# Seven chunks of two key tiles ahead of the first layer's last chunk, and a new share of the work between the engines

### What is the reference?

```python
mod = jax.nn.silu(c) @ w_ada + b_ada
shift, scale, gate = jnp.split(mod, 3, axis=-1)
h = rms_norm(x, norm_g) * (1.0 + scale[:, None, :]) + shift[:, None, :]
proj = h @ w_in
# split: x_lru, z_lru, q, k_cmp, v_cmp, k_slc, v_slc, k_win, v_win, gate_logits, z_nsa
h_lru = rg_lru(causal_depthwise_conv(x_lru, conv_w, conv_b), ...)  # 4 taps
y_lru = rms_norm(h_lru, g_out_lru) * jax.nn.silu(z_lru)
# rg_lru: r, i = sigmoid(block products of xc); a = exp(-8 r softplus(-lam))
#         u = sqrt(1 - a*a) * i * xc;  h[t] = a[t] h[t-1] + u[t]
o_nsa = nsa_branches(qh, kc, vc, ks, v_slc, kw, v_win, gate_logits)  # three attentions
y_nsa = rms_norm(o_nsa, g_out_nsa) * jax.nn.silu(z_nsa)
out = jnp.concatenate([y_lru, y_nsa], axis=-1) @ w_out
return x + gate[:, None, :] * out
```

### Which lines change?

The keys' weights are fetched ahead of the last chunk's weights. TensorE multiplies seven of eight chunks of the first two key tiles before the last first-layer chunk; ScalarE copies the turned chunk 7 out of its bank for that. ScalarE now writes the recurrence's input and the newest tap of the convolution, with the bias; VectorE does three taps. The boundary of the sequence is kept by clearing a few columns (`clear_edges`, and one product on GpSimd) in place of a mask on everything. The gates, decays, queries and roots stand in another order, two scans come before the keys' low parts, and the scaling of the masks goes to GpSimd. Of the output's gate a quarter (256 columns) stays on TensorE and three quarters go to VectorE, in six passes over rows. The core of the diff:

```diff
+            if k == KC - 1:
+                sp.wait_ge(x_ss, T)
+                sp.wait_ge(c_mm, 1)
+                sp.wait_ge(h_ready, 3)
+                for n in range(2):
+                    sp.dma_start(kv_raw[n][:].rearrange("p k n -> p (k n)"), w_kv[n]).then_inc(kv_in[n], 16)
             for part in (1, 0):
                 sp.dma_start(ada_w[k % ADA_SLOTS][:, part], ada[k, part]).then_inc(ada_in[k % ADA_SLOTS][part], 16)
             if k >= A_RAW:
...
+        g.wait_ge(h_lo_ready, KC)
+        for e in range(2):
+            rows = slice(e * HD, e * HD + HD)
+            gp.tensor_scalar(bias0[rows, :], bias0[rows, :], 0.5 ** (e + 1), None, ALU.mult).then_inc(bias_ready, 1)
+            gp.tensor_scalar(bias_c[rows, :], bias_c[rows, :], 0.5 ** (e + 1), None, ALU.mult).then_inc(bias_ready, 1)
+
+        g.wait_ge(bias_ready, 4)
+        g.wait_ge(a_ready, 3 * CT)
+        later = lru_d[:, :, OWN:S].rearrange("p c (b s) -> p c b s", s=OWN)[:, :, :, 0]
+        kept = keep[:, OWN - 1:S - 1].rearrange("p (b s) -> p b s", s=OWN)[:, :, 0]
+        link(gp.tensor_tensor(later, later, kept.unsqueeze(1).broadcast_to([P, CT, S // OWN - 1]), ALU.mult))
         g.wait_ge(ix_ready, CT)
-        g.wait_ge(sqrt_ready, 1)
         for ct in range(CT):
+            g.wait_ge(sqrt_ready, ct // 2 + 1)
             gp.tensor_tensor(lru_c[:, ct, :], lru_c[:, ct, :], lru_h[:, ct, :], ALU.mult).then_inc(lru_in, 1)
...
+        act.wait_ge(turned, KC)
+        sc.activation(x_t7[:], bank(B_T[(KC - 1) % 2]), ACT.Copy).then_inc(x_t2_ready, 1)
+
+        def kv_half(n):
             act.wait_ge(kv_in[n], 16)
             for k in range(0, 4, 2):
                 sc.activation(kv_hi[n][:, k:k + 2], kv_raw[n][:, k:k + 2], ACT.Copy).then_inc(kv_hi_ready, 1)
+
+        def lru_out(ct):
+            act.wait_ge(xl_done, ct + 1)
+            sc.activation(lru_x[:, ct, 3:S + 3], bank(B_X[ct]), ACT.Copy).then_inc(lru_x_ready, 1)
+
+        def newest_tap(ct):
+            act.wait_ge(xl_done, ct + 1)
+            sc.activation(lru_h[:, ct, :], bank(B_X[ct]), ACT.Identity, scale=cols_a[:, ct, R_CW + TAPS - 1:R_CW + TAPS],
+                          bias=cols_a[:, ct, R_CB:R_CB + 1]).then_inc(cb_ready, 1)
+
+        kv_half(0)
+        kv_half(1)
+        a_high(KC - 1)
+        h_parts(KC - 1)
+        lru_out(0)
+        lru_out(1)
+        newest_tap(0)
+        newest_tap(1)
+        lru_out(2)
+        lru_out(3)
+        newest_tap(2)
+        newest_tap(3)
         sc.activation(root[:, 5:6], eps[:], ACT.Tanh)
...
         rg_act(0)
+        decay(0)
         rg_act(1)
         tile_out(2)
-        decay(0)
         rg_act(2)
         decay(1)
-
+        rg_act(3)
+        tile_out(3)
+        decay(2)
         act.wait_ge(q_mm, 1)
         sc.activation(q_sqs[:], bank(B_Q)[:, 0:256], ACT.Square).then_inc(q_sqd, 1)
         sc.activation(gates[:].rearrange("p r a -> p (r a)"), bank(B_Q)[:, 256:WQ], ACT.Tanh, scale=0.5).then_inc(g_tanh, 1)
-        tile_out(3)
-        rg_act(3)
-        decay(2)
         decay(3)
...
+        sc.activation(root[:, 5:6], eps[:], ACT.Sqrt)
+        for n in range(2):
+            act.wait_ge(one_less_a2, n + 1)
+            sc.activation(lru_c[:, 2 * n:2 * n + 2], lru_c[:, 2 * n:2 * n + 2], ACT.Sqrt, scale=0.25).then_inc(sqrt_ready, 1)
         z_copy(0)
+        sc.activation(root[:, 6:7], eps[:], ACT.Exp)
         for b in range(2):
             act.wait_ge(kt_mm, b + 1)
             sc.activation(k_st[:, b, 0, :], bank(B_KT[b]), ACT.Identity, scale=gk[:, b:b + 1]).then_inc(k_hi, 1)
         act.wait_ge(qt_mm, 1)
         sc.activation(q_st[:, 0], bank(B_QT)[:, 0:2 * P].rearrange("p (a n) -> p a n", a=2), ACT.Copy).then_inc(q_hi, 1)
-
-
-        sc.activation(root[:, 5:6], eps[:], ACT.Sqrt)
...
+        def clear_edges(ct0):
+
+            dve.wait_ge(lru_x_ready, ct0 + 2)
+            edges = lru_x[:, ct0:ct0 + 2, OWN:S].rearrange("p c (b s) -> p c b s", s=OWN)[:, :, :, 0:3]
+            kept = keep[:, OWN - 3:S - 3].rearrange("p (b s) -> p b s", s=OWN)[:, :, 0:3]
+            link(v.tensor_tensor(edges, edges, kept.unsqueeze(1).broadcast_to([P, 2, S // OWN - 1, 3]), ALU.mult))
...
-            dve.wait_ge(cb_ready, CT)
-            for i in range(TAPS):
+            dve.wait_ge(cb_ready, ct0 + 2)
+            for i in range(TAPS - 1):
                 for ct in (ct0, ct0 + 1):
...
+        kv_low_part(1)
+        clear_edges(0)
+        conv(0)
+        clear_edges(2)
+        conv(2)
...
+        def gate_row(n, j):
+
+            dve.wait_ge(gate_in[(2, 3, 1)[n]], 16)
+            v.tensor_tensor_reduce(out=gate_r[n][:, j], in0=gate_r[n][:, j], in1=c_b[:], scale=0.5, scalar=0.0, op0=ALU.mult, op1=ALU.add,
+                                   accum_out=g_col[:, 2 * n + j:2 * n + j + 1]).then_inc(mod_step, 1)
...
+        key_sum(0)
+        key_sum(1)
+        dve.wait_ge(c_ready, 1)
+        v.tensor_copy(c_rep[:], c_silu[:].unsqueeze(2).broadcast_to([P, KC, 32])).then_inc(rep_ready, 1)
+        input_gate(0)
+        cmp_stack(0)
+        gate_row(0, 0)
+        input_gate(1)
+        gate_row(0, 1)
+        cmp_stack(1)
+        key_sum(2)
+        input_gate(2)
+        lru_factor(0)
+        input_gate(3)
+        key_sum(3)
...
+        key_scales()
+        lru_factor(1)
         v.tensor_tensor(qn[:].rearrange("p (g d) -> p g d", d=HD), bank(B_Q)[:, 0:256].rearrange("p (g d) -> p g d", d=HD),
                         rs_qk[:, 16:20].unsqueeze(2).broadcast_to([P, 4, HD]), ALU.mult).then_inc(qn_ready, 1)
...
-        input_gate(3)
-        lru_factor(0)
-        for e in range(2):
-            rows = slice(e * HD, e * HD + HD)
-            v.tensor_scalar(bias0[rows, :], bias0[rows, :], 0.5 ** (e + 1), None, ALU.mult).then_inc(bias_ready, 1)
-            v.tensor_scalar(bias_c[rows, :], bias_c[rows, :], 0.5 ** (e + 1), None, ALU.mult).then_inc(bias_ready, 1)
-        lru_factor(1)
+        lru_scan(0)
+        lru_scan(1)
...
+        for k in range(KC - 1):
+            first_layer(k)
+        pe.wait_ge(x_t2_ready, 2)
         kv_high(0, 0, 4)
         kv_high(1, 0, 4)
-        kv_high(0, 4, KC)
-        kv_high(1, 4, KC)
+        kv_high(0, 4, KC - 1)
+        kv_high(1, 4, KC - 1)
+        first_layer(KC - 1)
+        kv_high(0, KC - 1, KC)
+        kv_high(1, KC - 1, KC)
         kv_low(0)
         kv_low(1)
-        pe.wait_ge(lru_x_ready, 2)
+        gates_of(0)
         kv_high(2)
-        gates_of(0)
+        gates_of(1)
         kv_low(2)
-        kv_high(3, 0, 2)
-        gates_of(1)
-        kv_high(3, 2, KC)
+        kv_high(3, 0, 3)
         gates_of(2)
+        kv_high(3, 3, KC)
+        gates_of(3)
+        kv_low(3)
         q_project()
-        kv_low(3)
-        gates_of(3)
...
-        gate_partial(0)
```

More of the change, by code:

```diff
@@ L66, in build_program @@
     c_dram, cols_dram = dram("c_row", [1, D]), dram("cols", [P, COLS])
-    bg_dram, gate_rows = dram("b_gate", [1, D]), dram("gate_rows", [2, P, 2048])
-    ada, gate_w = dram("ada", [KC, 2, P, D]), dram("gate_w", [2, P, 2048])
+    bg_dram, gate_rows = dram("b_gate", [1, D]), dram("gate_rows", [3, P, 2048])
+    ada, gate_w = dram("ada", [KC, 2, P, D]), dram("gate_w", [P, 2048])
     w_a, w_kv, w_q = dram("w_a", [KC, P, WA]), dram("w_kv", [2, P, 2048]), dram("w_q", [2, P, 4 * 2 * WQ])
@@ L106, in build_program @@
     x_res, g_bc, base, res = [sb(n, [P, 512], r_ada + 2048 * i) for i, n in enumerate(("x_res", "g_bc", "base", "res"))]
-    gate_part = sb("gate_part", [P, 512], r_ada + 8192)
+    gate_part = sb("gate_part", [P, 256], r_ada + 8192)
     z_raw = sb("z_raw", [P, 2, 256], r_ada + 12288)
@@ L119, in build_program @@
     sq_out = [sb(f"sq_out{t}", [P, D], r_kv + 4096 * t) for t in range(T)]
-    x_t2 = sb("x_t2", [P, S], r_kv)
+    x_t2, x_t7 = sb("x_t2", [P, S], r_kv), sb("x_t7", [P, S], r_lru + 8256)
     kv_raw = [sb(f"kv_raw{n}", [P, 4, 512], r_kv + 8192 * n) for n in range(2)]
@@ L123, in build_program @@
     kv_hi = [sb(f"kv_hi{n}", [P, 4, 512], r_kv + 16384 + 8192 * n, F32R) for n in range(2)]
[L124 to L127, removed]
+    gate_r = [sb(f"gate_r{n}", [P, 2, D], at) for n, at in enumerate((r_ada + 8192, r_kv, r_kv + 16384))]
+    gate_in_w = sb("gate_w", [P, KC, 256], r_kv + 8192)
+    gate_diag = sb("gate_diag", [P, 6, P], r_ada + 9216)
+    g_col = small("g_col", [P, 6])
     q_w = [sb(f"q_w{n}", [P, 4, 2, WQ], r_q + 32 * WQ * n) for n in range(2)]
@@ L132, in build_program @@
     lru_h = sb("lru_h", [P, CT, S], r_lru + 8256)
-    pt = [sb("pt0", [P, KV, T, 256], r_a + 16384), sb("pt1", [P, KV, T, 256], r_t)]
+    pt = [sb("pt0", [P, KV, T, 256], r_a + 16384), sb("pt1", [P, KV, T, 256], r_kv + 24576)]
     h_f = [sb(f"h_f{n}", [P, S], r_t + 2048 * n) for n in range(H_RING)]
@@ L242, in sync_program @@
             sp.dma_start(a_raw[k % A_RAW][:], w_a[k]).then_inc(a_in[k % A_RAW], 16)
[L244 to L248, removed]
         for n in range(2):
@@ L268, in sync_program @@
```

(206 more changed lines are left out.)

16 lines of the change are left out of this document (2 added, 14 removed).

### What does the profiler show before the change?

The page is one execution under the profiler, slowest core; times in us unless marked ns, Lnnn a source line. Parts: engine busy times, 40 slices in busy tenths (PEclk is TensorE's granted clock), DMA queues, the critical chain, the costliest instruction groups (busy, mean ns, idle before and its releaser), DMA issues.

```text
span 132.3 us, 2058 instructions; the slowest of 8 cores (130.9 to 132.3 us)
## 1 busy us (share of the span) xinstructions
PE 116.0 (88%) x712; PEld 79.5 (60%) x712; DVE 111.7 (84%) x266; ACT 86.3 (65%) x162; POOL 9.1 (7%) x22
## 2 busy tenths in 40 slices
PE   2802179999999999999999999999999989999980
PEld 1201067878888887888885556566655647672650
DVE  3868599979899895489999999989987999995391
ACT  3298645866667437880113499988897889999400
POOL 6500000000000000000000000000009500000000
PEclk9999999999999999999999999999999999999997
DMA  2999999999999999999999973999999999950003
GB/s 32 193 305 276 352 354 323 332 328 338 332 325 342 344 331 308 335 287 340 374 332 315 381 255 87 320 275 315 297 317 337 339 302 243 336 218 2 0 0 82
DMA packets 7707, 36.06 MB, mean 273 GB/s; under 512 B 1041, under 2 KB 1425, under 8 KB 5394
## 3 DMA queue, kind: packets, MB, share of 16 engines
q1 hardware_dynamic: 7538, 35.81, 84.4%
q10 hardware_dynamic: 160, 0.13, 0.3%
HBM read 35.68 MB, written 0.26 MB: 272 GB/s over the span
## 4 chain that ended last, share of the span: by engine, by line
PE 68%; DVE 10%; DMA 8%; ACT 7%; issue 2%; SPq 2%; DVEq 0%; ACTq 0%
PE ps L919 26%; DMA xt<-x_rows 8%; PE ps L953 6%; PE ps L945 6%; PE ps L946 5%; PE ps L967 3%; PE ps L1066 3%; PE ps L976 3%; PE ps L987 3%; PE ps L1000 3%; PE ps L1101 3%; DVE sc_sb L780 2%; PE ps L904 2%; PE ps L1058 2%; DVE ada_w L604 2%
## 5 line engine op out<-in xcount | busy, mean ns | idle before, releaser
L919 PE MATMUL ps<-h_hl,a_hi 128*128 128x512 f32 x96 | 24.8, 406 | 0.3 <-ACT h_hl L360 0.3
L919 PEld LDWEIGHTS ps<-h_hl,a_hi 128*128 128x128 f32 x96 | 18.6, 196 | 5.0 <-ACT h_hl L360 1.2
L604 DVE CUSTOM_DVE_ANT_0 ada_w<-ada_w,c_b,cols_sb 128x1024 f32<-128x1024 f32 x16 | 20.5, 1280 | 0.6 <-DMA ada_w<-ada 0.4
L904 PE MATMUL ps<-ident,xt 128*128 128x128 f32 x32 | 6.6, 334 | 9.4 <-DVE xt L596 7.1
L352 ACT ACTIVATE a_hi<-a_raw 128x768 fp32r<-128x768 f32 x7 | 5.9, 848 | 11.0 <-DMA a_raw<-w_a 11.0
L919 PE MATMUL ps<-h_hl,a_lo 128*128 128x512 f32 x48 | 12.8, 401 | 0.0
L945 PE MATMUL ps<-kv_hi,h_hl 128*128 128x512 f32 x32 | 12.6, 393 | 0.0
L946 PE MATMUL ps<-kv_hi,h_hl 128*128 128x512 f32 x32 | 12.5, 390 | 0.0
L904 PEld LDWEIGHTS ps<-ident,xt 128*128 128x128 f32 x32 | 4.8, 168 | 12.5 <-issue 6.6
L326 POOL TENSOR_TENSOR lru_c<-lru_c,lru_h 128x512 f32<-128x512 f32 x4 | 5.2, 1326 | 93.4 <-ACT lru_c L446 93.4
L680 DVE SCALAR_TENSOR_TENSOR lru_h<-lru_x,cols_sb,lru_h 128x512 f32<-128x512 f32 x16 | 10.7, 745 | 0.0
(11 more groups left out here) (216 smaller groups left out, 237.8 us busy)
## 6 DMA issues: line engine op xcount, KB each, us to landing
ada_w<-ada SPq DMA_DIRECT2D x16, 512.0 KB, 15.1
w<-w SPq DMA_DIRECT2D x2, 2048.0 KB, 32.9
out_w<-w_o SPq DMA_DIRECT2D x4, 1024.0 KB, 19.1
a_raw<-w_a SPq DMA_DIRECT2D x8, 384.0 KB, 15.8
q_w<-w_q SPq DMA_DIRECT2D x2, 1072.0 KB, 26.2
xt<-x_rows SPq DMA_DIRECT2D x4, 512.0 KB, 8.0
kv_raw<-w_kv SPq DMA_DIRECT2D x2, 1024.0 KB, 19.4
zn_w<-w_z SPq DMA_DIRECT2D x2, 1024.0 KB, 16.0
```

The costliest lines, as they stand in the source:

```text
L604: v.tensor_tensor_reduce(out=r[:, part], in0=r[:, part], in1=c_b[:], scale=0.5, scalar=b_col[:, part, k:k + 1], op0=ALU.mult, op1=ALU.add, ...
L904: last = flip(dst[:, t * P:(t + 1) * P], xt[:, t, k * P:(k + 1) * P], ident[:])
L919: return mm(dst, w[k % A_HL][:, m * P:(m + 1) * P], h[:, k, :], start=start, stop=stop)
```

### What were the times without the change?

| | before |
|---|---|
| median of 3 runs | 134.88 us (134.57 to 135.01) |
| the profiled execution's own time | 134.42 us |
| its span (slowest core) | 132.3 us |
| PE (TensorE matmuls) busy | 116.0 us, 88% |
| DVE (VectorE) busy | 111.7 us, 84% |
| ACT (ScalarE) busy | 86.3 us, 65% |
| POOL (GpSimd) busy | 9.1 us, 7% |
| chain that ended last | PE 68%, DVE 10%, DMA 8%, ACT 7% |

### What did the forecast say?

TensorE was taken to bound the kernel where the change acts. Losses of 3.2 us against returns of 1.5 summed to 1.3 to 1.7 us slower, shaded down for overlapping waits to 136.0 us, range 133.4 to 137.6 us.

### Did it help?

Change in run time: +3.0%.

The changed kernel takes 138.73 us (138.62 to 138.81, 4 runs), the kernel before 134.80 us in the same series: a ratio of 1.030 (95% interval 1.027 to 1.032), 3.9 us slower. The profiled execution took 138.67 us, with a span of 136.9 us against 132.3. In the later runs many cores were granted a lower TensorE clock, in the kernel before as well; there I compare cores whose mean granted clock was 0.99 or more, by their spans or by the stretch from the first first-layer product to the end of the last result. That stretch has a median of 114.7 us over the eight cores of the changed kernel, 110.35 before, so 4.35 us more.

What follows compares the result with a forecast made beforehand.

Steps and rivals of the forecast that it cites:

- the sum of the waits from the query product on: Late query product: the chain behind it costs 0.9 us more than the next product hides; transfers taken to have slack.
- one group of gate products leaves it: On TensorE: one of the two groups of gate products is removed, half of 2.1 us, so 1.0 us returned.
- The first gate product waits 0.5 us for the convolution: Behind the first layer: the convolution starts 6.3 us of TensorE time later, so the first gates wait 0.5 us.
- The first decay holds back the second gate activation: ScalarE: decay 0 waits for the input gate; gate activation 1 ends at 78.0, wanted at 76.2, 1.8 us lost.
- The query's chain: Behind the query product: last decay, recurrence factor and query's squares, about 4.7 us, 0.9 more than the next product hides.
- The returns: 1.5 us in all: 1.0 from removed gate products, 0.5 near the end between key splits and first softmax.
- The sum was shaded down because waits overlap: Total: the sum of 1.3 to 1.7 us slower is shaded down, since the waits overlap.
- The transfers behind the query product have slack: Transfers that wait for the query product start later, but are taken to have slack; no loss counted.
- The strongest way to the other side: Relieved ScalarE and VectorE keep ahead of TensorE, no wait appears: 133.4 us; faster by over 0.3% given 0.27.

### Why was the prediction wrong?

The measured time, 138.73 us, lies outside the range of 133.4 to 137.6 us; the direction, slower, was right. The main cause of the loss: the new orders make TensorE ask for six results before they are there, and it waits 5.8 us for them where the kernel before waited 0.5; 1.0 us of removed matmuls came back. Most of it lies in ScalarE's and VectorE's orders, in which operations stand behind others that finish late. Moving three operations there, with nothing else changed, took 2.75 us of 4.35 away on cores at full clock (spans of 133.3 against 136.05 us, on one chip).

The step that failed is the sum of the waits from the query product on. The forecast had 0.9 us there and two stages at nothing; measured were 1.93, 0.78 and 1.07 us. The steps one by one:

- *TensorE bounds the kernel, and one group of gate products leaves it: 1.0 us.* Right: 16 matmuls with 1.07 us busy are left of 32 with 2.1.
- *The first gate product waits 0.5 us for the convolution.* The wait was 0.47 us, but the forecast's own terms do not give its number, so the agreement is in part luck. A last chunk that ends at 62.3 us, 2.7 us of copies and 4.0 us of taps make 69.0, where TensorE would want the result near 66.8: 2.2 us. In the trace ScalarE's copies began at 61.23 us, before the last chunk's end, and the product needs five of the six taps (4.06 us). With the last chunk put back ahead of the keys the wait went away.
- *The first decay holds back the second gate activation, 1.8 us.* The mechanism was right, the size was off. The activation ended at 77.7 us (the forecast says 78.0, its terms add up to 78.4), but TensorE itself came later than forecast, at 76.7 and not 76.2, so that 1.05 us were lost. With the decay behind that activation the wait went, and 0.65 us of it reached the end.
- *The query's chain is 4.7 us long, 0.9 us longer than the product that hides it.* Here a term was mis-sized. The forecast took the last decay (2.3 us) as the middle of that chain. It ran beside it, on ScalarE. What was in it are twelve small VectorE operations of the inverse root, 0.21 us apart, 2.55 us from 89.21 to 91.76, and then the recurrence factor of 1.23 us. The chain took 5.4 us from the end of the query product, the next product hid 3.45 us of it and not 3.8, and TensorE waited 1.93. With the factor behind the query scaling the wait was 0.68 us.
- *The returns are 1.5 us.* Half a microsecond of this failed. The wait of 0.48 us ahead of the last scores did go, but an equal one came up one product earlier, for a ScalarE copy of the turned weights, at the place where the removed gate products (1.07 us) stood before.
- *Nothing was forecast for the sums of squares of the compressed keys, and 0.78 us were lost there.* They now stand ahead of the first value products, which used to cover the time until VectorE had their last input ready. This was read from the traces and not tried.
- *Nothing was forecast for the last stage, and 1.07 us were lost in it.* The third gate quarter on VectorE ends in a row of 1.22 us behind the weights of the compressed attention; ScalarE's two diagonals wait for it, and the copy that TensorE wants stands behind them. With the row moved into VectorE's idle time ahead of the exponentials the wait fell to 0.28 us.
- *The sum was shaded down because waits overlap.* They did not: three single gains of 1.05, 0.6 and 0.65 us gave 2.3 when tried alone and 2.6 together (a stretch of 112.1 against 114.7 us, the mean of two cores). Without the shading the forecast would still have been near 136.4.
- *The transfers behind the query product have slack.* Nothing contradicts it: no wait of TensorE behind that point is put down to a transfer, though the first of them was issued at 88.25 us.

Against the forecast's 1.7 us slower, the terms that were too small add 1.03, 0.78, 1.07 and 0.48 us and the one that was too large takes 0.75 off, which gives 4.3.

The strongest way to the other side, that ScalarE and VectorE keep ahead of TensorE, failed at the first gate product already. Putting the last chunk back ahead of the keys gives 1.3 us by the start of the hidden products (median of eight cores) and 1.3 to 1.8 us at the end, so the placing accounts for less than half; the rest lies in the order of the query stage and of the stages behind it. What remains open is what an edit would make of the gap of 0.78 us, how much of the 0.48 us wait could be removed, and 0.4 us of the stretch that no wait accounts for.

### What carries over to other kernels?

Where one engine is dense, forecast for each product that waits the whole queue of the engine that releases it, up to the last wait in it, and go on to the last stage of the kernel. Add the small operations: twelve of 0.18 us took 2.55 us, more than the one large one of 1.23. Work taken off the dense engine is worth its time only if what it becomes elsewhere doesn't stand ahead of something that engine needs: here the removed products gave 1.0 us, and a late row of 1.22 us on VectorE cost 1.07. Waits with different releasers, one behind the other on the dense engine, added up here; a forecast that shades them needs a reason from the trace.

### What did the runs show of the hardware?

The granted TensorE clock did not always stay at full. In several executions it stood at 1.00, then fell to 0.81 and stayed there until TensorE's dense work was over: at 95 to 97 us on one chip, at 24 to 28 us on another, on which the kernel before took 150.81 us in place of 134.80. The Trainium skill, "TensorE: Matmul & The Clock Gate", in the section "Seeing it yourself", states a peak-current limit that takes a whole die to 13/16 of the clock once three of its cores run dense matmuls. The level agrees: 13/16 is 0.8125, and the windows show 0.81. The rest does not agree with every run here. In one execution cores 6 and 7 kept 0.997 and 1.000 while cores 4 and 5 had 0.847 and 0.846 on the mean, so the die did not fall as one. In the first series all eight cores of the changed kernel had 0.99 or more in each of four executions, with TensorE in dense matmuls from 19 us on.
